# Indexed attention: five low-weight subtractions on GpSimd, one mask product per head, one copy per pair of turned probabilities, output rounded by VectorE

## What was changed

- GpSimd subtracts k0, v0, v1, out0 and out1 (`pool_rest`, a copy of `dve_rest` for GpSimd that also waits until `lo_ready` has reached its own number, since two engines now raise that count). VectorE keeps k1, moved from before the index scores to behind them, and out2, moved to p = 5 of the pair phase. The subtractions that stood between the top-k rounds and at p = 2, 3 and 4 are gone from VectorE.
- ScalarE rounds the two latent key tiles (`high(1)`) before the ReLU of heads 0 and 1, no longer behind it, and rounds k1 two steps later.
- The mask of a head is one product of 384 columns.
- Banks 4 and 5 are one tensor, `turn_pair`, and one ScalarE instruction copies both heads' turned probabilities (768 columns).
- `y_hi` of each pair is written by VectorE, behind a wait on values of that pair, in the same loop.

```diff
+        def pool_rest(pool, g):
+            slot = g % RING
+            pool.wait_ge(hi_ready, g + 1)
+            pool.wait_ge(lo_ready, g)
+            nc.gpsimd.tensor_tensor(w_lo[:, slot, 0:WIDTHS[g]], raw[:, slot, 0:WIDTHS[g]],
+                                    w_hi[:, slot, 0:WIDTHS[g]].bitcast(F32), ALU.subtract).then_inc(lo_ready, 1)
...
@@ dve_dsa
-            dve_rest(dve, k.piece0)
-
-            dve_rest(dve, k.piece0 + 1)
...
+            dve.wait_ge(lo_ready, k.piece0 + 1)
+            dve_rest(dve, k.piece0 + 1)
             for r in range(TOPK // 8):
-                if r in (1, 3):
-                    dve_rest(dve, v.piece0 + r // 2)
...
-                if p in (2, 3, 4):
-                    dve_rest(dve, v.piece0 + p)
+                if p == 5:
+                    dve.wait_ge(lo_ready, v.piece0 + 4)
+                    dve_rest(dve, v.piece0 + 4)
                 if p > 2:
                     pair_low(dve, dsa, p - 3)
+                if 1 < p < HEADS // 2 + 2:
+                    dsa.wait(dve, "o", p - 1)
+                    nc.vector.tensor_copy(y_hi[:, p - 2, META:T],
+                                          dsa.out(p - 2)[:, 0:SEQ]).then_inc(y_hi_ready, 1)
@@ act_dsa
+            high(1)
             relus(0, 1)
-            high(1)
-            act_round(act, k.piece0 + 1)
             queries(5)
             relus(2, 3)
             queries(6)
+            act_round(act, k.piece0 + 1)
             relus(4, 5)
...
-            for p in range(HEADS // 2 + 2):
+            for p in range(HEADS // 2 + 1):
                 if p < HEADS // 2:
                     pair_exps(act, dsa, p)
-                if 1 <= p <= HEADS // 2:
-                    pair_copies(act, dsa, p - 1)
-                if p > 1:
-                    pair_high(act, dsa, p - 2)
+                if p:
+                    dsa.wait(act, "turned", 2 * p)
+                    nc.scalar.activation(dsa.pt[:, (p - 1) % 2, :, :], turn_pair[:, :, 0:3 * P],
+                                         ACT.Copy).then_inc(dsa.s["pt"], 2)
@@ pool_dsa
+            v0 = LIN["dsa_v"].piece0
+            for g in (LIN["dsa_k"].piece0, v0, v0 + 1, v0 + 2, v0 + 3):
+                pool_rest(pool, g)
@@ pe_dsa, masks
-                    nc.tensor.matmul(dsa.score_bank(2 * p + j)[:, 0:2 * P], ident_r[:], pick[:, 0:2 * P],
-                                     start=False, stop=False, skip_group_check=True)
-                    nc.tensor.matmul(dsa.score_bank(2 * p + j)[:, 2 * P:3 * P], ident_r[:], pick[:, 2 * P:3 * P],
+                    nc.tensor.matmul(dsa.score_bank(2 * p + j)[:, 0:3 * P], ident_r[:], pick[:],
                                      start=False, stop=True, skip_group_check=True).then_inc(dsa.s["scores"], 1)
```

More of the change, by code:

```diff
@@ L176, in prm_col, with psum @@
             return prm[0:n, a:a + 1] if isinstance(a, int) else prm[0:n, bass.ds(a, 1)]
-        bank = [ctx.enter_context(nc.psum_tensor(f"bank{i}", [P, 512], F32)) for i in range(8)]
+        def psum(name, shape):
+            return ctx.enter_context(nc.psum_tensor(name, shape, F32))
+        bank = [psum(f"bank{i}", [P, 512]) for i in range(4)]
+        turn_pair = psum("turn_pair", [P, 2, 512])
+        bank += [turn_pair[:, 0, :], turn_pair[:, 1, :], psum("bank6", [P, 512]), psum("bank7", [P, 512])]
         ident = C("ident")
```

## The program it belongs to

```python
proj = h @ w_in                     # -> c_q, c_kv, k_idx, w_idx
q_nope = (rms_norm_2(c_q, g_q) @ w_uq)       # 16 heads x 64
q_idx = (c_q @ w_qi)                         # 8 index heads x 64
rel = relu(einsum(q_idx, k_idx));  score = einsum(w_idx, rel)      # [query, key]
score = where(key <= query, score, NEG)
_, idx = top_k(score, 64)                    # 64 keys a query
logits = (q . k over the chosen keys) * scale + bias
p = softmax(where(valid, logits, NEG));  o = p @ v
return o @ w_o
```

## Where the time went without the edit

| what | value |
|---|---|
| median of 3 runs | 1236.37 us (1235.79 to 1237.06) |
| profiled execution, its own time | 1237.25 us |
| its span, first to last instruction | 1235.5 us |
| granted TensorE clock, mean | 0.997 of full speed |
| busy share of the span: PE, DVE, ACT, POOL | 99%, 72%, 56%, 15% |
| indexed attention, within the span | about 956 to 1031 us |

### Its profile

One profiled execution on the slowest core, in us unless ns is written; L12 is line 12 of the kernel. 1 busy time (PEld: TensorE's weight loads), 2 busy tenths in 40 slices (PEclk: granted clock), 3 DMA queues, 4 the chain that ended last, 5 costly groups with the idle time before them and its releaser, 6 DMA issues.

```text
span 1235.5 us, 25760 instructions
## 1 busy us (share of the span) xinstructions
PE 1217.7 (99%) x9364; PEld 1133.1 (92%) x9364; DVE 895.5 (72%) x1671; ACT 692.2 (56%) x1271; POOL 180.1 (15%) x215
## 2 busy tenths in 40 slices
PE   9999999999999999999999999999999999999997
PEld 7899999999999889999989999888889978888887
DVE  7697688878546869888756667988555797887553
ACT  7666356555434656555545555777444586777442
POOL 1433150000112333000010004100011105000010
PEclk9999999999999999999999999999999999999999
DMA  8223258766543336556654444655566623655652
GB/s 290 82 87 121 86 169 226 208 197 202 188 156 120 103 120 208 184 187 191 219 169 134 140 154 130 199 190 189 186 186 198 188 86 115 194 188 184 195 192 75
DMA packets 60545, 205.00 MB, mean 166 GB/s; under 512 B 6144, under 2 KB 14768, under 8 KB 60464
## 3 DMA queue, kind: packets, MB, share of 16 engines
q1 hardware_dynamic: 56144, 199.51, 51.6%
q10 hardware_dynamic: 4320, 4.38, 1.1%
HBM read 199.67 MB, written 4.19 MB: 165 GB/s over the span
## 4 chain that ended last, share of the span: by engine, by line
PE 87%; DVE 9%; ACT 3%; issue 1%; POOL 0%; DVEq 0%; ACTq 0%
PE bank L345 21%; PE bank L343 16%; PE bank L344 15%; PE bank L341 11%; PE bank L325 9%; PE bank L328 5%; DVE w_lo L279 3%; DVE cb L719 2%; DVE x L419 1%; PE bank L1718 1%; PE bank L1705 1%; PE bank L1728 1%; ACT w_hi L270 1%; ACT sm_s L1785 1%; DVE h L470 0%
## 5 line engine op out<-in xcount | busy, mean ns | idle before, releaser
L279 DVE TENSOR_TENSOR w_lo<-raw,w_hi 128x1024 fp32r<-128x1024 f32 (+1 forms) x356 | 459.5, 1293 | 161.8 <-ACT w_hi L270 160.9
L270 ACT ACTIVATE w_hi<-raw 128x1024 fp32r<-128x1024 f32 (+1 forms) x356 | 384.7, 1083 | 205.8 <-PE bank L345 198.7
L343 PE MATMUL bank<-x,w_hi 128*128 128x272 f32 (+2 forms) x1240 | 357.6, 288 | 0.0
L345 PE MATMUL bank<-x,w_lo 128*128 128x272 f32 (+2 forms) x1240 | 352.9, 285 | 0.0
L344 PE MATMUL bank<-x,w_hi 128*128 128x272 f32 (+2 forms) x1240 | 352.8, 285 | 0.0
L343 PEld LDWEIGHTS bank<-x,w_hi 128*128 128x128 f32 x1240 | 233.5, 188 | 2.2 <-DVE w_lo L279 0.6
L344 PEld LDWEIGHTS bank<-x,w_hi 128*128 128x128 f32 x1240 | 233.5, 188 | 0.4
L345 PEld LDWEIGHTS bank<-x,w_lo 128*128 128x128 f32 x1240 | 233.4, 188 | 0.0
L341 PE MATMUL bank<-m,w_hi 128*128 128x512 f32 x448 | 155.4, 390 | 0.0
L345 PE MATMUL bank<-m,w_lo 128*128 128x256 f32 x512 | 144.2, 282 | 0.0
L325 PE MATMUL bank<-x,w_hi 128*128 128x512 f32 x512 | 130.2, 395 | 0.6 <-DVE x L419 0.6
(11 more groups left out here) (363 smaller groups left out, 1950.2 us busy)
## 6 DMA issues: line engine op xcount, KB each, us to landing
raw<-w_up SPq DMA_DIRECT2D x88, 512.0 KB, 4.0
raw<-w_mlp_up SPq DMA_DIRECT2D x64, 512.0 KB, 4.2
raw<-w_mlp_down SPq DMA_DIRECT2D x64, 512.0 KB, 4.1
raw<-w_down SPq DMA_DIRECT2D x32, 704.0 KB, 4.0
raw<-w_mix_in SPq DMA_DIRECT2D x28, 512.0 KB, 4.3
raw<-w_moba_in SPq DMA_DIRECT2D x24, 512.0 KB, 4.0
raw<-w_swa_in SPq DMA_DIRECT2D x12, 512.0 KB, 3.6
raw<-w_mix_out SPq DMA_DIRECT2D x8, 512.0 KB, 3.6
```

What stands on the lines that cost most here:

```text
L270: nc.scalar.activation(w_hi[:, slot, 0:WIDTHS[g]], raw[:, slot, 0:WIDTHS[g]], ACT.Copy).then_inc(hi_ready, 1)
L279: nc.vector.tensor_tensor(w_lo[:, slot, 0:WIDTHS[g]], raw[:, slot, 0:WIDTHS[g]], w_hi[:, slot, 0:WIDTHS[g]].bitcast(F32), ALU.subtract).th ...
L343: nc.tensor.matmul(out, whi, xh, start=(chunk == 0), stop=False)
L345: mm = nc.tensor.matmul(out, wlo, xh, start=False, stop=end)
```

## Forecast, written ahead of the run

PE was taken as the bound (87% of the chain that ended last), with VectorE the bound in the pair phase. Head -1.2 and round trip +4.6 gave +3.4 on a median of 1236.37: 1239.8 us, range 1236.3 to 1242.8.

## Timing with the edit

The kernel needs nearly the same time, 0.35% more.

The changed kernel takes 1241.08 us (median of 8 runs, 1239.30 to 1243.66) against 1236.71 (8 runs, 1235.57 to 1239.37). The ratio is 1.0035 with a 95% interval of 1.0026 to 1.0044: 3.2 to 5.4 us slower. Forecast were 1239.8 us and +3.4. The profiled execution took 1241.11 us with a span of 1239.3, against 1237.25 and 1235.5.

A forecast was written before the change was run, and what follows sets the result against it.

The forecast's parts named there:

- The round trip: Pair phase: VectorE's y_hi copy waits 1.54 us through PE each turn; turns of 4.12 us, +4.6 us together.
- Rival 1: Pair phase: the round trip hides, so moving y_hi to VectorE pays; 1234.6 us without any waits; chance 0.15.
- The head: Index products: ScalarE's new order ends two ReLU stalls of PE, both pairs at 0.92 us; -1.2 us.
- Rival 4: Index products: the head wins nothing, since another ReLU holds PE; 1241.0 us; chance 0.07.
- Scores and pick: Index scores and top-k: scores start 3.4 us earlier, worth nothing by themselves; pick at 994.2, hidden with 3 us to spare.
- GpSimd: Subtractions of k0 to out1: 2.4 us each, all hidden; by the port rule only the pick could be caught.
- rival 3: dsa_v: GpSimd's subtractions take 6.2 us each, v1 is 4.2 us late for PE; 1244 us; chance 0.04.
- Rival 2: Top-k: GpSimd holds up VectorE's max and match_replace, +6.6 us; 1246 us; chance 0.05.
- The merges: Pair phase: merged mask product and merged copy are hidden; 0 us, bounds -0.2 to +0.2.
- The sum: Whole kernel: -1.2 + 4.6 = +3.4 us, 1239.8 us against the median 1236.37.

The follow-up runs named there:

- e1: The changed kernel with y_hi of each pair written by ScalarE again, behind the merged copy; ratio .9983 to the kernel before.
- e5: The kernel before with only the y_hi copy moved to VectorE, behind a wait for values(p-2); ratio 1.0046.
- e4: The kernel before with k0, v0, v1 on GpSimd, k1 behind the scores and ScalarE's new order, pair phase as before; ratio .9983.
- e10: The kernel before with k0, v0 and v1 on GpSimd and k1 behind the scores, but ScalarE in its old order; ratio .9996.
- e8: The changed kernel with both merges undone (two mask products a head, two copies a pair); ratio 1.0032 to the kernel before.
- e3: The changed kernel with values(p-1) ahead of turn(p) on PE; ratio .9992 to the kernel before.
- e11: e6 with both merges undone (two mask products a head, two copies a pair); ratio .9970 to the kernel before.
- e7: e6 with values(p-1) ahead of turn(p) on PE; ratio .9983 to the kernel before.
- e6: The changed kernel with y_hi back on ScalarE and out2 subtracted by GpSimd as well; ratio .9976 to the kernel before.
- e2: The changed kernel with VectorE's y_hi copy one turn later, waiting for values(p-3); ratio .9991 to the kernel before.

## Review

### Why the prediction was right

**The round trip** (forecast +4.6 from R(0) to N(6)): 26.38 - 21.75 = +4.63. Its terms hold one by one: the wait with nothing in it was forecast at 1.5 and is 1.45 plus the gap ahead of the instruction; those with `y_lo` in them 1.21, and 1012.45 + 0.33 = 1012.78 to 1013.98 is 1.20; at p = 5 none to speak of. The turn was to be 4.12 and is 4.11 to 4.13. The forecast copied 1.54 us from ScalarE's `y_hi` of before, and the wait was as long on another engine, since it is made of turn and values on PE, whoever waits. Rival 1 (the round trip hides) falls with e1 and e5. It lived on PE's gaps, which were real; but PE could not use them for values, which was queued behind the product that had the gap.

**The head** (forecast -1.2): -1.11. The products of heads 4 and 5 take 0.92, those of 6 and 7 1.02 in place of the 0.92 forecast, which is the 0.1. Rival 4 falls with e4. The size is right, but the reason is right for one stall only. The text gave both to ScalarE's order. In e10 the second one, 0.65 us, goes with ScalarE's old order: it was ScalarE's wait for VectorE's scores. That the sum still came out is luck in part: the change moved k1 behind the scores too.

**Scores and pick.** Score start was to come 3.4 earlier and came 3.1 earlier by the common zero; the pick 3.5 and came 3.44. R(0) then waits for PE for 2.73 us: the pick is hidden, as forecast. But the text calls the time won at the start of the scores worth nothing by itself, and there it was wrong: the 0.65 us above come from it. The row that shows the wait, 1.26 us ahead of the ReLU of head 4, was in the trace of the kernel before.

**GpSimd.** 2.4 us was taken; its rows, k0 and then the four others:

```profile
974.53 2.37 POOL L293 TENSOR_TENSOR w_lo<-raw,w_hi 128x1024 fp32r<-128x1024 f32 x1 [5.98 <-ACT w_hi L275]
985.36 10.09 POOL L293 TENSOR_TENSOR w_lo<-raw,w_hi 128x1024 fp32r<-128x1024 f32 x4 [8.46 <-DVE w_lo L284]
```

2.37 us for the first, and 10.09 for four. That is 2.52 for each of the four, the gap to the next one included. v0 is ready near 985.36 + 2.4 = 987.8, where 987.2 was forecast, and PE's first product of `dsa_v` comes at 990.69: rival 3 falls. Rival 2 falls with `MAX8`, 0.61 us beside GpSimd and 0.61 to 0.62 without it.

The pick, though, was held, as the prediction said it could be: it began at 994.65, the four subtractions ended at 985.36 + 10.09 = 995.45, and it took 1.02 us in place of 0.36; in e4 and e10, where GpSimd has stopped by then, it takes 0.36 again. By the Trainium skill (SBUF — State Buffer, section SBUF: two separate sides, with its part Who interferes with whom) an instruction of VectorE in a 2-port mode and one of GpSimd exclude each other for their whole length, and an instruction of VectorE with at most one SBUF input outside such a mode doesn't contend. These rows agree for `MAX8`, and for the pick if it runs in such a mode, which no row says. Here it cost nothing, with 2.73 us of slack behind it.

**The merges** (0, bounds -0.2 and +0.2): 0.0 by e8. ScalarE's slack was read off one window (5.52 of 6.30); the one before it has 6.84 of 7.10. Nothing hung on it: after the change ScalarE is busy 2.68 of 4.11 us in a turn.

**The sum** (+3.4): 68.65 - 65.13 = +3.52 by the common zero, and 3.48 at the first eviction of `dsa_out`. The median moved by 4.4 (3.2 to 5.4), which takes in both; the trace has no place for the other 0.9 us, and the last section shows what moves whole runs by that much. That it is this here was not shown. The forecast of 1239.8 stood on a median of 1236.37, and the later one of the same kernel is 1236.71. At 1.0035 the kernel lies beyond the 0.2% line, though not far.

### What to carry to other kernels

In engines with queues in order, ask of every added wait which work of the waiting engine the awaited result hangs on: if engine A waits for B's step k, and on B step k is queued behind a step that needs A's last output, the turn becomes the whole round trip (4.11 us here), however short the moved work is (0.34 us). Each of three changes of order ends it: take the result one turn later (3.03), or let B do it first (3.00), or leave the work with an engine whose wait holds nobody up (2.86 with ScalarE). And when one edit brings several things, as the orders of two engines and GpSimd here, undo each alone before any is credited: two stalls that look alike (1.48 and 1.56 us) had two causes; a merge or swap that pays beside one bound (e3, e11) may do nothing or cost beside another (e8, e7).

### What the runs showed of the hardware

**TensorE's granted clock differs between executions of the same code, by 1.6 us a time.** Windows, columns as above, from 124 to 130 us, in code that is the same in all kernels; first the kernel before, then e4, then e1:

```profile
124.00:126.00 2.00, 2.00 (x18) 1.91 (x18) 0.00 (x0) 0.34 (x2) 0.00 (x0) 0.83 0.00 0
126.00:128.00 2.00, 2.00 (x11) 2.00 (x11) 1.59 (x3) 1.06 (x1) 0.00 (x0) 0.50 0.00 0
128.00:130.00 2.00, 2.00 (x15) 2.00 (x14) 1.43 (x5) 0.00 (x0) 0.00 (x0) 0.81 0.53 141
```
```profile
126.00:128.00 2.00, 2.00 (x19) 2.00 (x18) 1.87 (x4) 1.06 (x1) 0.00 (x0) 1.00 0.00 0
```
```profile
128.00:130.00 2.00, 2.00 (x11) 2.00 (x11) 1.77 (x6) 0.00 (x1) 0.00 (x0) 0.50 0.27 43
```

In the kernel before the clock falls to the 1.2 GHz level (0.50) near 125 us and is back at 2.4 near 129; in e4 it doesn't fall there; in e1 it stays down longer. The cast of the identity comes at 955.77, 954.51 and 957.10 us: the shifts ahead of the common zero are these. Ahead of the fall PE had no idle time in the record, but part of its work was narrow. Its timeline in the kernel before:

```profile
123.22 1.06 PE L1477 MATMUL bank<-qk_t,vn 16*128 16x16 f32 x8
```

These eight products of 16 rows stand there in e4 too. The Trainium skill (TensorE: Matmul & The Clock Gate, Part 1) says that the gate's monitor does not restart with the kernel, so that the point of a change differs between runs, which would fit; no run here tests it.

The runs of the kernel before lie in three groups, 1235.4 to 1236.3, 1237.0 to 1237.7 and 1238.5 to 1239.4 us, with mean granted clocks of 0.998, 0.997 and 0.996. So the fastest runs are the ones with the least of it, and compared with each other they give what the traces give from the common zero to h, for all experiments but e8 within 0.2 us: -1.1 and -1.11 for e4, -3.3 and -3.36 for e6, -1.4 and -1.49 for e2. For after and e8 they give 0.2 and 0.6 us more than the trace (+3.7 and +3.48, +4.1 and +3.52), with only 8 and 6 runs. A median of a few runs of this kernel carries a us of this, which is as much as most of the edits here are worth.

**In e5 it fell behind the pair phase.** Windows of e5, then of the changed kernel:

```profile
1025.00:1026.00 1.00, 1.00 (x8) 0.49 (x4) 0.00 (x0) 0.30 (x1) 0.00 (x0) 0.50 0.00 0
1026.00:1028.00 2.00, 2.00 (x11) 1.90 (x10) 1.75 (x7) 0.00 (x0) 0.00 (x0) 0.50 0.00 0
```
```profile
1025.00:1028.00 3.00, 3.00 (x27) 2.51 (x27) 1.85 (x8) 0.81 (x1) 0.00 (x0) 1.00 0.03 5
```

Both have PE idle 2.31 us ahead of turn(6); in e5 the clock then stood at 0.50 from 1025 to 1028, in the changed kernel it stayed at 1.00. N(6) to h takes 12.25 us in e5 and 10.67 after: 1.6 us. The five runs of e5 took 1241.62 to 1243.15, all about 1.5 us or more above 1235.5 + 4.66, at mean clocks of 0.997 or less. In the profiled execution of e5 the clock had not fallen before (1.00 from 124 to 130 us, where it fell in the changed kernel). That PE's waits cost a second time here, through the clock, would fit but is not shown. Why it struck e5 and not the changed kernel, whose waits are the same, stays open: one execution of each was profiled.
